# Delta stage: another order of transfers, decay and second block inversion, and shorter window keys and values

### Which function is being tuned?

```python
def reference(x, ...):                       # one layer, SEQ 1024, D_MODEL 1024, float32
    h = rms_norm(x, g_mix_pre)
    y = hybrid_mixer(h, w_in, ...)
    x = x + rms_norm(y, g_mix_post)
    h = rms_norm(x, g_ff_pre)
    return x + rms_norm(squared_relu_mlp(h, w_ff1, w_ff2), g_ff_post)

def hybrid_mixer(h, w_in, ...):
    (gq, gk, gv, gz, ga, gb, nq, nkv, ngate, sq, sk, sv, merge) = split(h @ w_in)
    y_a = gated_deltanet(gq, gk, gv, gz, ga, gb, ...)       # chunks of 64, triangular inverse, scan over chunks
    y_b = native_sparse_attention(nq, nkv, ngate, ...)      # compressed + selected + window of 512 keys
    y_c = stick_breaking_attention(sq, sk, sv)
    gate = sigmoid(merge)
    return (gate[0] * (y_a @ w_br_gdn) + gate[1] * (y_b @ w_br_nsa) + gate[2] * (y_c @ w_br_sb)) @ w_out

# in native_sparse_attention, for a block of 128 queries that starts at q0:
kwt = keys[q0 - WINDOW : q0 + Q_BLOCK]       # window branch: 512 + 128 = 640 tokens of k_win and v_win
```

### What was edited?

- SP's list: four `piece_in` stand ahead instead of three, and each `piece_out(q)` is followed by `piece_in(q + 4)`. `blocks_in(0)` stands after `piece_in(4)`, `blocks_out(0)` after `piece_in(5)`, `blocks_in(1)` after `piece_in(6)`, `blocks_out(1)` after `piece_in(7)`. From p = 8 the turn is `piece_in(p)`, `piece_out(p - 4)`. The load of `svraw` stays in the turn of p = 13 and so stands ahead of `piece_out(9)` now.
- DVE's list: the decay of pair 3 stands ahead of `solve(0)`, and `solve(1)` stands inside pair 0, ahead of level 6.
- The weights of the slices: 10 instead of 9 after each of the first seven tiles, 44 instead of 40 after the eighth, and 24 more at the step z6B of pair 0. The sum stays 672.
- The window pair is projected, copied, stored, loaded and transposed for tokens 384 to 1023 only: the first half of pieces 12 and 13 has 128 columns instead of 512 (48 slices in all), five value tiles instead of eight are transposed, and 640 instead of 1024 columns are copied.

```diff
--- before.py
+++ after.py
@@ -651,7 +651,7 @@
         POINTS = PRE + [f"{q}{n}" for q in range(PAIRS) for n in PE_STEPS]
         FILL = {"tokB": 14, "xzB": 6, "y4B": 6, "z4B": 6, "t4B": 6, "y5B": 6, "z5B": 6, "t5B": 6, "y6B": 6, "z6B": 3} | {
             n: 8 for n in SCAN}
-        weights = [9] * (TB - 1) + [40] + [FILL.get(n, 0.5) for n in PE_STEPS] * PAIRS
+        weights = [10] * (TB - 1) + [44] + [FILL.get(n, 0.5) + (24 if (q, n) == (0, "z6B") else 0) for q in range(PAIRS) for n in PE_STEPS]
         FIRST_SLICES = 36
         fixed, flexible = sum(weights[:TB]), sum(weights[TB:])
         SCALE = (SLICES - FIRST_SLICES - fixed) / flexible
@@ -661,6 +661,13 @@
         def slices_before(point):
             i = POINTS.index(point)
             return slices_after[i - 1] if i else FIRST_SLICES
+
+        def first_token(piece):
+
+            return WIN0 if piece in (S_KW, S_VW) else 0
+
+        def tokens_of(j):
+            return slice(max(first_token(j // 2), 512 * (j % 2)), 512 * (j % 2) + 512)
 
         def pe_slice(pe, i):
             j, n = divmod(i, PER_JOB)
@@ -671,9 +678,10 @@
                 pe.wait_ge(w_split, p + 1)
                 if j >= 2:
                     pe.wait_ge(half_evac, j - 1)
-            s = slice(half * 512, half * 512 + 512)
+            s = tokens_of(j)
             w, r = ((w_hi, hT_hi), (w_hi, hT_lo), (w_lo, hT_hi))[part]
-            last = nc.tensor.matmul(PS[:, 6 + half, :], w[b][:, k, :], r[:, k, s], start=(n == 0), stop=(n == PER_JOB - 1))
+            last = nc.tensor.matmul(PS[:, 6 + half, s.start - 512 * half:512], w[b][:, k, :], r[:, k, s],
+                                    start=(n == 0), stop=(n == PER_JOB - 1))
             if n == PER_JOB - 1:
                 last.then_inc(half_done, 1)
 
@@ -684,7 +692,8 @@
                 act.wait_ge(half_done, j + 1)
                 if half == 0 and piece >= 2:
                     act.wait_ge(stored[piece % 2], 16 * (piece // 2))
-                nc.scalar.activation(staging[piece % 2][:, half * 512:half * 512 + 512], PS[:, 6 + half, :],
+                s = tokens_of(j)
+                nc.scalar.activation(staging[piece % 2][:, s], PS[:, 6 + half, s.start - 512 * half:512],
                                      ACT.Copy).then_inc(half_evac, 1)
 
         skT, svraw = at("skT", 92.25, [4, T]), at("svraw", 108.25, [4, T])
@@ -692,6 +701,8 @@
         sb_in, neg_in = sem("sb_in"), sem("neg_in")
         sk_in = [sem(f"sk_in{m}") for m in range(2)]
 
+        AHEAD_IN = 4
+
         def sp_delta(sp):
             sp.dma_start(sneg[:], A["c_sb"]).then_inc(neg_in, 16)
 
@@ -700,7 +711,8 @@
 
             def piece_out(q):
                 sp.wait_ge(half_evac, 2 * q + 2)
-                sp.dma_start(staged[q], staging[q % 2][:]).then_inc(stored[q % 2], 16)
+                ts = slice(first_token(q), T)
+                sp.dma_start(staged[q][:, ts], staging[q % 2][:, ts]).then_inc(stored[q % 2], 16)
 
             def blocks_in(g):
 
@@ -726,20 +738,19 @@
                         for h2 in range(2):
                             sp.dma_start(D16[HB[c], GT * g:GT * g + GT, 2 * h2 + p], src[c, p][:, :, h2]).then_inc(
                                 out_loaded, 16)
-            piece_in(0)
-            piece_in(1)
-            piece_in(2)
-            blocks_in(0)
-            piece_out(0)
-            piece_in(3)
-            blocks_out(0)
-            piece_out(1)
-            piece_in(4)
-            blocks_in(1)
-            piece_out(2)
-            piece_in(5)
+            for piece in range(AHEAD_IN):
+                piece_in(piece)
+            for q in range(AHEAD_IN):
+                if q == 1:
+                    blocks_in(0)
+                if q == 2:
+                    blocks_out(0)
+                piece_out(q)
+                piece_in(q + AHEAD_IN)
+                if q == 2:
+                    blocks_in(1)
             blocks_out(1)
-            for piece in range(6, NST + 3):
+            for piece in range(2 * AHEAD_IN, NST + AHEAD_IN):
                 if piece < NST:
                     piece_in(piece)
                 if piece == NST - 1:
@@ -748,7 +759,7 @@
                     for i in range(2):
                         sp.wait_ge(stored[i], 16 * (S_KC // 2))
                     sp.dma_start(svraw[:], staged[S_SV:S_SV + 4].rearrange("m p t -> p m t")).then_inc(sb_in, 16)
-                piece_out(piece - 3)
+                piece_out(piece - AHEAD_IN)
             GP.wait(sp, PAIRS - 1, "csB")
             for m in (0, 2):
                 sp.dma_start(skT[:, m:m + 2], staged[S_SK + m:S_SK + m + 2].rearrange("m p t -> p m t")).then_inc(
@@ -920,13 +931,14 @@
             for ab in range(2):
                 dstep(nc.vector.memset(Z[ab][BOT, :, TOP], 0.0))
 
-            def prepare(q):
-
+            def decay(q):
                 for ab, x in enumerate("AB"):
                     dve.wait_ge(pre_gram, 2 * q + ab + 1)
                     PV.done(tt(DT[ab][:], bank4(3 * ab), overh(gc("dneg")), ALU.add))
                     PV.wait(dve, q, "dm" + x)
                     PV.done(tt(DT[ab][:], DT[ab][:], overd(gcs[:, 2 * q + ab]), ALU.subtract))
+
+            def prepare(q):
                 for ab, x in enumerate("AB"):
                     t = 2 * q + ab
                     dve.wait_ge(pre_exp, t + 1)
@@ -961,7 +973,7 @@
                     else:
                         ins.then_inc(solved, 1)
 
-            def levels_of(q):
+            def levels_of(q, between):
                 for ab, x in enumerate("AB"):
                     t = 2 * q + ab
                     GP.wait(dve, q, "tok" + x)
@@ -978,6 +990,8 @@
                                mask("d16").rearrange("p h (m i) -> p h m i", i=SOLVED), ALU.mult))
                     GV.done(tt(U[ab][:], AC[t][:], mask("l4"), ALU.mult))
                 for l in LV:
+                    if l == LV[-1]:
+                        between()
                     if l + 1 < LV[-1]:
                         for ab, x in enumerate("AB"):
                             GP.wait(dve, q, f"y{l}{x}")
@@ -1010,14 +1024,14 @@
                     GV.done(tt(S[:], S[:], bank4(3 * ab + 2), ALU.add))
                     GV.wait(dve, q, "s" + x)
             for q in range(PAIRS - 1):
+                decay(q)
                 prepare(q)
+            decay(PAIRS - 1)
             solve(0)
             prepare(PAIRS - 1)
             for q in range(PAIRS):
-                levels_of(q)
+                levels_of(q, lambda: solve(1) if q == 0 else None)
                 scan(q)
-                if q == 0:
-                    solve(1)
 
             dve.wait_ge(qS_read, 1)
             dstep(tt(qS[:], qS[:], overd(eg[:, OWN]), ALU.mult))
@@ -1171,12 +1185,14 @@
             sp.dma_start(consts[:, 0:o], A["c_nsa"]).then_inc(n_in, 16)
             sp.dma_start(wcmp[1][:], A["cmp_wv"]).then_inc(wc_in[1], 16)
             for dst, s in ((kwin, S_KW), (kslc, S_KS)):
-                sp.dma_start(dst[:], staged[s]).then_inc(k_in, 16)
+                ts = slice(first_token(s), T)
+                sp.dma_start(dst[:, ts], staged[s][:, ts]).then_inc(k_in, 16)
             for i in range(GRAW, len(EARLY)):
                 load_gate(sp, i)
             sp.wait_ge(v_tr, 4)
             for i, s in enumerate((S_VW, S_VS)):
-                sp.dma_start(vraw[i][:], staged[s]).then_inc(vraw_in, 16)
+                ts = slice(first_token(s), T)
+                sp.dma_start(vraw[i][:, ts], staged[s][:, ts]).then_inc(vraw_in, 16)
             sp.wait_ge(kc_done, 2)
             for i in range(2):
                 load_late(sp, i)
@@ -1220,7 +1236,7 @@
                 src = vraw[i - 4][:]
             if i:
                 pe.wait_ge(v_tok, i)
-            for t in range(TB):
+            for t in range(TB - WT if i == 4 else 0, TB):
                 last = nc.tensor.transpose(pair(2)[:, t * P:(t + 1) * P], src[:, t * P:(t + 1) * P], ident[:])
             last.then_inc(v_tr, 1)
 
@@ -1229,7 +1245,8 @@
             dve.wait_ge(v_tr, i + 1)
             if i == 4:
                 dve.wait_ge(kc_done, 2)
-            nc.vector.tensor_copy(dst.rearrange("p t n -> p (t n)"), pair(2)).then_inc(v_tok, 1)
+            first = TB - WT if i == 4 else 0
+            nc.vector.tensor_copy(dst[:, first:TB].rearrange("p t n -> p (t n)"), pair(2)[:, first * P:T]).then_inc(v_tok, 1)
 
         def pe_compress(pe, k):
             pe.wait_ge(win_ok, k + 1)
```

### Where does the old version spend its time?

How to read it: one execution, slowest core, us unless ns; L and a number is a source line. 1 busy time by engine, 2 the same in 40 slices (tenths; PEclk the granted TensorE clock), 3 DMA queues, 4 the chain that set the end, 5 groups by cost and what they waited for, 6 DMA issues and landing times.

```text
span 796.6 us, 9798 instructions; the slowest of 8 cores (788.5 to 796.6 us)
## 1 busy us (share of the span) xinstructions
PE 694.6 (87%) x4058; PEld 530.5 (67%) x4058; DVE 436.0 (55%) x599; ACT 283.9 (36%) x365; POOL 94.2 (12%) x56
## 2 busy tenths in 40 slices
PE   2959999998869964999999679699999987699996
PEld 1726888886757853787887545456567765588885
DVE  2433335648984260132232256887774448789984
ACT  3332143242112101112121223545524274667772
POOL 0012331332012103111120000010300000000000
PEclk9979999999979995999999979989989998899999
DMA  8491111100223006111140296612215069779990
GB/s 280 148 308 54 53 37 47 50 30 2 65 56 77 1 9 190 54 53 54 53 156 31 101 311 228 211 54 80 66 39 187 1 210 353 255 258 349 343 343 27
DMA packets 31068, 104.06 MB, mean 131 GB/s; under 512 B 12416, under 2 KB 13104, under 8 KB 24880
## 3 DMA queue, kind: packets, MB, share of 16 engines
q1 hardware_dynamic: 31024, 103.44, 38.7%
HBM read 95.04 MB, written 8.39 MB: 130 GB/s over the span
## 4 chain that ended last, share of the span: by engine, by line
PE 76%; DVE 13%; DMA 5%; issue 2%; ACT 2%; SPq 1%; POOL 0%; PEldq 0%; DVEq 0%; PEld 0%; POOLq 0%
PE PS L676 17%; PE PS L1684 13%; PE PS L244 12%; PE PS L1132 6%; PE PS L768 4%; PE PS L1406 3%; PE PS L1428 3%; PE PS L452 2%; PE PS L1463 2%; DMA own_raw<-in_w_own 2%; PE PS L1414 1%; DVE late_lo L1670 1%; PE PS L379 1%; PE PS L799 1%; PE PS L773 1%
## 5 line engine op out<-in xcount | busy, mean ns | idle before, releaser
L676 PE MATMUL PS<-hT_hi,w_hi 128*128 128x512 f32 x224 | 94.0, 420 | 23.6 <-POOL w_lo L231 16.8
L1670 DVE TENSOR_TENSOR late_lo<-ring,late_hi 128x2048 fp32r<-128x2048 f32 x41 | 93.5, 2289 | 10.8 <-ACT late_hi L1666 10.7
L676 PE MATMUL PS<-hT_hi,w_lo 128*128 128x512 f32 x224 | 93.1, 416 | 0.0
L676 PE MATMUL PS<-hT_lo,w_hi 128*128 128x512 f32 x224 | 92.2, 412 | 0.0
L1666 ACT ACTIVATE late_hi<-ring 128x2048 fp32r<-128x2048 f32 x41 | 78.2, 1915 | 18.4 <-PE PS L1684 15.9
L676 PEld LDWEIGHTS PS<-hT_hi,w_hi 128*128 128x128 f32 x224 | 43.7, 195 | 32.4 <-POOL w_lo L231 17.2
L229 POOL CAST w_hi<-w_raw 128x1024 fp32r<-128x1024 f32 x23 | 24.5, 1064 | 334.2 <-DMA w_raw<-in_w_ctx 142.2
L231 POOL TENSOR_TENSOR w_lo<-w_raw,w_hi 128x1024 fp32r<-128x1024 f32 x23 | 58.3, 2537 | 1.8
L1132 PE MATMUL PS<-gate_raw,h_own 128*128 128x512 f32 x96 | 49.2, 640 | 0.8 <-ACT gates L1148 0.8
L676 PEld LDWEIGHTS PS<-hT_hi,w_lo 128*128 128x128 f32 x224 | 43.5, 194 | 8.9
L676 PEld LDWEIGHTS PS<-hT_lo,w_hi 128*128 128x128 f32 x224 | 43.6, 195 | 8.6
(11 more groups left out here) (316 smaller groups left out, 1324.2 us busy)
## 6 DMA issues: line engine op xcount, KB each, us to landing
ring<-in_w_own SPq DMA_DIRECT2D x42, 1024.0 KB, 9.9
gate_raw<-in_w_own SPq DMA_DIRECT2D x24, 512.0 KB, 7.7
w_raw<-in_w_ctx SPq DMA_DIRECT2D x23, 512.0 KB, 3.2
own_raw<-in_w_own SPq DMA_DIRECT2D x4, 2048.0 KB, 12.9
staged<-staging SPq DMA_DIRECT2D x14, 512.0 KB, 3.3
xin<-in_x SPq DMA_DIRECT2D x8, 512.0 KB, 6.0
svraw<-staged SPq DMA_DIRECT2D x1, 2048.0 KB, 11.3
skT<-staged SPq DMA_DIRECT2D x2, 1024.0 KB, 8.8
```

Of the source, the lines that this page charges most:

```text
L676: last = nc.tensor.matmul(PS[:, 6 + half, :], w[b][:, k, :], r[:, k, s], start=(n == 0), stop=(n == PER_JOB - 1))
L1670: nc.vector.tensor_tensor(late_lo[i % NSPLIT][:], ring[i % NRAW][:], late_hi[i % NSPLIT][:].bitcast(F32), ALU.subtract).then_inc(late_low, 1)
```

### What were the times without the change?

| | before |
|---|---|
| median of 2 runs | 840.46 us (812.67 and 868.25) |
| profiled execution | 798.39 us |
| its span on the slowest core | 796.6 us (cores 788.5 to 796.6) |
| PE busy | 694.6 us, 87% |
| DVE busy | 436.0 us, 55% |
| ACT busy | 283.9 us, 36% |
| POOL busy | 94.2 us, 12% |

### What did the forecast say?

PE's work and idle time were taken to bound the delta phase from pair 0 on. Terms of -20.4, -1, -5.5, +10.7 and -0.8 summed to -17.0, from 798.4 to 781.4 us; range 769 to 823 us.

### Faster or slower?

Change in run time: -2.1%.

| | before | after |
|---|---|---|
| median | 812.49 us (10 runs) | 783.14 us (11 runs) |
| lowest | 798.85 us | 781.07 us |
| profiled execution | 798.39 us | 783.34 us |
| span of core 4 | 796.6 us | 779.9 us |

The ratio is 0.9791, with a 95% interval of 0.9773 to 0.9810: 2.1% faster, where 781.4 us and 2.1% had been forecast.

The account below looks back on a forecast made before the run.

Parts of the forecast that it names:

- Term 1: Delta phase, pair 1: PE's long stall on piece 6's late weights goes, with half-clock time behind it; -20.4 us.
- the rival in which the freed time is taken again: Delta phase: DVE's contention with splits, solve(1) in pair 0 and pair 3's product give time back; 790.4 us, chance 0.12.
- Term 2: Start of delta phase: evacuation wait goes, PE waits some 6 us ahead of pair 0 instead; -1 us, between -4 and +3.
- Term 3: Window pair's 48 slices at 128 columns, 0.101 us each instead of 0.227; -5.5 us, bounds nothing and 8.2.
- The rival that they save nothing: Window pair: short fp32r matmuls take as long as 512-column ones; 786.9 us, chance 0.12.
- Term 4: Pair 3: piece 9's store lands late behind svraw, ACT and PE wait; 8.0 us idle, 2.7 half clock, +10.7 us.
- The rival that the store is in time: Pair 3: the small store may overtake svraw, so no new wait; 770.7 us, chance 0.12.
- Term 5: Attention phase: five instead of eight window value tiles transposed and copied; -0.8 us, bounds 0 and -2.
- the rival in which it stays at half: Pair 3: after the wait for the store PE's clock stays at half to the pair's end; 814.7 us, chance 0.06.

Follow-up runs that it names:

- the store first: Changed kernel with the store piece_out(9) moved ahead of the wait for tokB and of svraw in SP's list; ratio to before 0.9671, delta phase 245.9 us.

### Why was the prediction right, and where not?

*Term 1, the long stall, -20.4.* The number held: pair 1 fell by 22.5 us, 1.8 of it from 8 slices fewer, so -20.7. The reason given was half wrong. The prediction said that no piece is late because `piece_in(6)` and `piece_in(7)` stand ahead of `blocks_out(1)`, and gave the move of `solve(1)` no part in the gain, only a cost, which it put at nothing. The cost was indeed nothing: from 243 to 384 us PE on core 4 waits 0.2 us in all, so the slices of z6B cover it, and the rival in which the freed time is taken again fell. The gain was the reverse of what was said: the move of `solve(1)` alone gives the whole term (0.9744, with pair 1 at 48.1 us), the list alone gives nothing in the end (1.0005), and without the move the changed kernel loses 15.9 us in pair 1. That the number held although the list was credited with it was luck: both moves came together.

*Term 2, the start of the phase, -1.* Missed, inside its bounds. Pair 0 starts 2.2 us later, counted from the first tile, and takes 4.1 us more, for 27 slices more behind it at its end (299 for 272), 6.1 us at 0.227: +0.2. PE's new wait ahead of pair 0 came as said, 6.1 us. The term was mis-sized by 1.2 us, and the collisions of DVE with POOL's splits, which I had left in the bound, are a part of it. Core 4 after, DVE and POOL, then the kernel before, DVE:

```profile
193.22 2.83 DVE L945 TENSOR_TENSOR DT<-DT,small 128x512 f32<-128x512 f32 x1
...
202.09 0.69 DVE L939 TENSOR_TENSOR DT<-DT,small 128x512 f32<-128x512 f32 x1
...
218.32 2.24 DVE L945 TENSOR_TENSOR DT<-DT,small 128x512 f32<-128x512 f32 x1
...
234.87 0.86 DVE L950 TENSOR_TENSOR AC<-PS,DT 64x256 f32<-64x256 f32 x2
```

```profile
192.84 2.67 POOL L231 TENSOR_TENSOR w_lo<-w_raw,w_hi 128x1024 fp32r<-128x1024 f32 x1
217.42 2.59 POOL L231 TENSOR_TENSOR w_lo<-w_raw,w_hi 128x1024 fp32r<-128x1024 f32 x1
234.27 2.76 POOL L231 TENSOR_TENSOR w_lo<-w_raw,w_hi 128x1024 fp32r<-128x1024 f32 x1
```

```profile
191.97 1.53 DVE L933 TENSOR_TENSOR DT<-DT,small 128x512 f32<-128x512 f32 x1
```

A step of 0.69 us takes 2.83 or 2.24 while a split runs, and both fell on DVE's way to a product that PE waited for. Such collisions are not new: the first of these steps was stretched before too, to 1.53, and PE's wait for its product grew from 2.2 to 4.0 us. DVE's last product of pair 3 comes 3.7 us later in all, counted from the first tile, and for 2.3 us of that DVE stood longer waiting for PE (4.9 for 2.6); how much the collisions are of the 1.2 no run separates.

*Term 3, the short slices, -5.5.* 4.1 by the medians of pair 3 with the full window and without. Where no store holds pair 3 up, it is more: from before to the store first the medians fell from 55.1 to 47.7 us, 2.0 of it from 9 slices fewer, which leaves 5.4. A slice took 0.113 us for 0.101. The rival that they save nothing fell.

*Term 4, the new wait, +10.7.* Right in place, cause and size: 7.8 us of idle time on the core that was forecast from (8.0), 2.5 of half clock (2.7); 10.8 us between core 4 after and core 4 of the store first, where the wait was longest, and 8.4 us in the ratio, which is what the medians of pair 3 give (8.5). The rival that the store is in time fell on all eight cores. The rule of the Trainium skill that bears on it (DMA: Bandwidth & Descriptors, Queues, rings and completion order) is that on each DMA engine the descriptors of a queue are consumed in ring order; the trace agrees: the store was issued 0.4 us behind the load and landed 11.9 us later, after the load's 11.0.

*Term 5, the attention phase, -0.8.* The rest of core 4's span fell by 0.9. On the eight cores that stretch takes 337.7 to 340.0 us before and 337.3 to 340.0 after, so it is not shown that the short window did it.

*The clock* rose again in pair 3 after 5 us, so the rival in which it stays at half fell.

The total was right because terms 1, 3 and 4 were sized from rows of the same work, and the misses were small beside the sum. What the sum hid is that the change holds a part that loses: without SP's new list it would have been 8 us faster. With the old list the other parts (weights, decay, short window) bring the delta phase from the 251.9 us of `solve(1)` alone to 244.9; most of that can be the short slices, and the rest was not taken apart.

### What carries over to other kernels?

A wait in an in-order queue is paid by what stands behind it: before moving transfers ahead of a wait, look at whether the work that the wait is for can come earlier, since that helps everything behind it. When loads are moved forward, the stores stay behind; follow each buffer from its store to the evacuation that wants it again, and to what the evacuating engine does next. And fill an idle time of a busy engine only as far as the later steps can spare the work that hid the others' steps.

### What did the runs show of the hardware?

A split on POOL stretches a VectorE step with both inputs in SBUF from 0.69 to as much as 2.83 us, while a step with one input in PSUM (L950 at 234.87) keeps its time beside a split. The Trainium skill (GPSIMD Engine Reference, Specifications) states that GpSimd's SBUF interfaces are shared with VectorE, with contention for instructions with two SBUF inputs; the trace agrees, by these rows. I had not expected a factor of 4, nor that one slice more per tile would stretch the step of the first product from 1.53 to 2.83 us. An fp32r matmul of 128 columns took 0.113 us from start to start, half of the 0.227 of 512 columns rather than a quarter.
